# Token sums of the raw input in a seven-product FFN: 1/rms moved from the input to the finished blocks

**Trace summary.** One profiled execution on the slowest core, in us unless ns is written; L12 is line 12 of the kernel. 1 busy time (PEld: TensorE's weight loads), 2 busy tenths in 40 slices (PEclk: granted clock), 3 DMA queues, 4 the chain that ended last, 5 costly groups with the idle time before them and its releaser, 6 DMA issues.

```text
span 1787.3 us, 30000 instructions
## 1 busy us (share of the span) xinstructions
PE 1764.1 (99%) x12169; PEld 1717.7 (96%) x12169; DVE 1269.7 (71%) x1597; ACT 785.2 (44%) x1144; POOL 130.1 (7%) x258
## 2 busy tenths in 40 slices
PE   8999999999999999999999999999999999999998
PEld 8899999999999999999989989999999999999998
DVE  7873784586788875787787887877857945863764
ACT  5551552354487742344245245234334523541544
POOL 4000000000012110111101001100200000000000
PEclk9999999999999999999999999999999999999999
DMA  5223231322422253353444336346622322323222
GB/s 152 86 71 93 72 95 59 91 80 65 133 69 83 62 153 106 115 176 94 119 142 136 95 100 180 111 124 205 209 80 61 88 76 83 95 71 92 74 67 87
DMA packets 274288, 185.57 MB, mean 104 GB/s; under 512 B 8492, under 2 KB 261620, under 8 KB 273920
## 3 DMA queue, kind: packets, MB, share of 16 engines
q1 hardware_dynamic: 241136, 129.52, 25.4%
q0 software_dynamic: 10240, 35.86, 6.4%
q10 hardware_dynamic: 22800, 18.62, 3.2%
HBM read 161.43 MB, written 22.53 MB: 103 GB/s over the span
## 4 chain that ended last, share of the span: by engine, by line
PE 89%; DVE 6%; ACT 2%; issue 1%; DMA 0%; ACTq 0%; DVEq 0%
PE pu L755 57%; PE pn L822 12%; PE pu L822 12%; PE pn L1062 1%; PE pn L955 1%; PE pn L1085 1%; PE pn L1104 1%; PE pn L1079 1%; DVE w_lo L1863 1%; DVE x_full L1857 1%; ACT w_hi L1213 0%; PE pn L1051 0%; PE pu L1134 0%; PE pn L1116 0%; DVE squares L1857 0%
## 5 line engine op out<-in xcount | busy, mean ns | idle before, releaser
L755 PE MATMUL pu<-act_hi,w_hi 128*128 128x320 f32 x1940 | 452.1, 314 | 0.6 <-DVE xc L1857 0.4
L755 PE MATMUL pu<-act_lo,w_hi 128*128 128x320 f32 x1940 | 442.2, 309 | 0.0
L755 PE MATMUL pu<-act_hi,w_lo 128*128 128x320 f32 x1940 | 442.1, 309 | 0.0
L1863 DVE TENSOR_TENSOR w_lo<-w_raw,w_hi 128x1024 fp32r<-128x1024 f32 x168 | 205.5, 1223 | 212.6 <-ACT w_hi L1213 211.3
L755 PEld LDWEIGHTS pu<-act_hi,w_hi 128*128 128x128 f32 x1940 | 323.4, 188 | 13.7 <-issue 11.6
L755 PEld LDWEIGHTS pu<-act_lo,w_hi 128*128 128x128 f32 x1940 | 324.7, 188 | 0.9 <-DVE act_lo L1908 0.7
L755 PEld LDWEIGHTS pu<-act_hi,w_lo 128*128 128x128 f32 x1940 | 324.8, 188 | 0.0
L1213 ACT ACTIVATE w_hi<-w_raw 128x1024 fp32r<-128x1024 f32 x168 | 177.2, 1055 | 256.8 <-PE pu L755 239.5
L1702 ACT ACTIVATE lmat<-lmat 128x1024 f32<-128x1024 f32 x20 | 21.2, 1059 | 135.1 <-DVE lmat L2501 135.1
L755 PE MATMUL pu<-x_hi,w_hi 128*128 128x320 f32 x288 | 67.1, 315 | 5.3 <-DVE x_lo L1973 4.0
L822 PE MATMUL pu<-t_hi,s_hi 128*128 128x320 f32 x216 | 67.0, 310 | 2.6 <-DVE s_lo L2103 2.6
(11 more groups left out here) (433 smaller groups left out, 3664.9 us busy)
## 6 DMA issues: line engine op xcount, KB each, us to landing
w_raw<-in_w_in_dram SPq DMA_DIRECT2D x73, 512.0 KB, 3.9
w_raw<-in_ffn_w_up_dram SPq DMA_DIRECT2D x72, 256.0 KB, 3.5
xq<-in_ffn_w_up_dram SPq DMA_DIRECT2D x72, 256.0 KB, 4.0
w_raw<-in_ffn_w_down_dram SPq DMA_DIRECT2D x32, 512.0 KB, 3.9
da_rep<-e_spill POOLq DMA_DIRECT2D x20, 512.0 KB, 4.2
w_raw<-in_w_br_ssd_dram SPq DMA_DIRECT2D x16, 512.0 KB, 3.7
w_raw<-in_ffn_w_up_dram SPq DMA_DIRECT2D x15, 512.0 KB, 3.8
w_raw<-in_ffn_w_down_dram SPq DMA_DIRECT2D x16, 384.0 KB, 3.4
```

The source lines that it names most:

```text
L755: ins = pe.matmul(dst[:, h, :], w[:, side, c, :], a[:, k, h * HALF:(h + 1) * HALF], start=(at == 0), stop=(at == n - 1))
L1863: dve.tensor_tensor(w_lo[:, side, :, :], w_raw[:, side, :, :], w_hi[:, side, :, :].bitcast(F32), ALU.subtract).then_inc(s["w_lo_done"], 1)
```

**Old kernel.**

| | us |
|---|---|
| median of 3 runs | 1790.06 (1789.39 to 1790.55) |
| the profiled execution, its own time | 1789.18 |
| its span, first to last instruction | 1787.3 |
| TensorE busy in it | 1764.1 |
| VectorE busy | 1269.7 |
| ScalarE busy | 785.2 |

**Task.**

```python
D_MODEL, FFN_DIM, EPS = 1024, 2816, 1e-6
def _rmsnorm(x, g):
    inv = lax.rsqrt(jnp.mean(xf * xf, axis=-1, keepdims=True) + EPS)
    return (xf * inv).astype(x.dtype) * g
def _swiglu(x, w_up, w_down):
    gate, up = jnp.split(x @ w_up, 2, axis=-1)
    return (jax.nn.silu(gate) * up) @ w_down
...
    x = x + 0.5 * _swiglu(_rmsnorm(x, p['norm_ffn1_g']), p['ffn1_w_up'], p['ffn1_w_down'])
    mix, lcv, lh, scv, sh = _mixer(_rmsnorm(x, p['norm_mix_g']), lru_conv_buf, lru_h0, ssd_conv_buf, ssd_h0, p)
    x = x + mix
    x = x + 0.5 * _swiglu(_rmsnorm(x, p['norm_ffn2_g']), p['ffn2_w_up'], p['ffn2_w_down'])
```

**Patch.** The normalised input is not made any more. `x_hi` and `x_lo` stay the residual times the norm weight through all 22 tiles. ScalarE writes the same product, unrounded, into `x_full` (eight copies with a scale, right behind `rstd`), and the half sums are taken of it. `rstd` multiplies finished blocks instead: in a plain tile by `up_gate`, now for all four; in a pair by two new operations, one on the gate block in PSUM ahead of the tanh (`U_SCALED`) and one on `ff_a`. `normalise`, `cut_whole`, `whole_lo`, `scaled_gate`, `scaled_hidden` and their semaphores go. The half sums and their cuts stand elsewhere among the plain tiles.

```diff
-Q_PER, C_PER, SUM_PER, CUT_PER, U_PER = 7, 4, 3, 5, 2
+Q_PER, C_PER, SUM_PER, CUT_PER, U_PER = 7, 4, 3, 5, 3
...
-U_UP2, U_GATE2 = 1, 2
+U_UP2, U_GATE2, U_SCALED = 1, 2, 3
...
@@ TensorE: products, ffn @@
-                    if whole is not None and k % 2 == 0:
-                        pe.wait_ge(s["bn_lo"], whole + k // 2 + 1)
...
-                            unit(uu, ou, 2, 2, i, x_hi, x_lo, whole=4 * int(u != U_FFN1) if i == 2 else None)
-                            unit(uu + 1, ou + 1, 2, 2, i, x_hi, x_lo, read=i == 1)
+                            unit(uu, ou, 2, 2, i, x_hi, x_lo)
+                            unit(uu + 1, ou + 1, 2, 2, i, x_hi, x_lo)
...
@@ ScalarE: ffn @@
             def ffn(u, o, ci, n_norm, mid_hi, final):
+                f = int(final)
                 norm_rstd(n_norm, 1.0 / D_MODEL)
-                f = int(final)
+                for k in range(KT):
+                    if final and k == 0:
+                        act.wait_ge(s["out_ready"], o)
+                    act.activation(gained(k), resid[:, k, :], ACT.Copy,
+                                   scale=v(V_NF2 + k) if final else g1[:, k:k + 1]).then_inc(s["xf_a"], 1)
...
-                        for c in range(4):
-                            cut_whole(c)
-                        take(uu + 1, ou + 1, 2, 2, 1)
-                        up_hidden(1)
-                        take(uu, ou, 2, 2, 2)
-                        scaled_gate(2)
-                        cut_half_sums(*TN_ORDER[:2])
-                        take(uu + 1, ou + 1, 2, 2, 2)
-                        up_hidden(2)
-                        cut_half_sums(*TN_ORDER[2:])
+                        up_pair(1)
+                        cut_half_sums(*TN_ORDER)
+                        up_pair(2)
...
-                act.wait_ge(s["st_u"], U_PER * m + U_GATE2)
+                act.wait_ge(s["st_u"], U_PER * m + U_SCALED)
...
@@ VectorE: ffn @@
-                    def normalise(k0, k1):
-                        for k in range(k0, k1):
-                            gain = v(V_NF2 + k) if final else g1[:, k:k + 1]
-                            stt(normed(k, 1)[:, 0, :], resid[:, k, :], gain, rstd[:, :], ALU.mult, ALU.mult).then_inc(s["xf_v"], 1)
...
-                    def whole_lo(c):
-                        dve.wait_ge(s["bn_hi"], 4 * f + c + 1)
-                        dve.tensor_tensor(x_lo[:, 2 * c:2 * c + 2, :], normed(2 * c, 2),
-                                          x_hi[:, 2 * c:2 * c + 2, :].bitcast(F32), ALU.subtract).then_inc(s["bn_lo"], 1)
...
+                        half_sums(*TN_ORDER[:2])
+                        up_gate(1)
+                        half_sums(*TN_ORDER[2:])
+                        up_hidden(1)
+                        up_lo(1)
+                        up_gate(2)
+                        half_sums_lo(0, 1)
+                        up_hidden(2)
                         up_lo(2)
+                        half_sums_lo(2, 3)
                         add_blocks(run)
                         cut_s2(run)
-                        scaled_gate(3, False)
+                        up_gate(3, ahead=False)
                         cut_w1(run)
-                        half_sums_lo(1)
                         cut_s31(run)
-                        scaled_hidden(3, False)
-                        before = lambda: (up_lo(3), half_sums_lo(2), half_sums_lo(3))
+                        up_hidden(3, False)
+                        before, behind = lambda: up_lo(3), None
...
@@ VectorE: seven_out, seven_pair @@
                 seven_gate(m, tile)
+                dve.wait_ge(s["ff_s"], steps_before(tile) + 1)
+                dve.tensor_tensor(ff_a[:, :], ff_a[:, :], rstd[:, :], ALU.mult).then_inc(s["ff_s"], 1)
...
                 dve.tensor_tensor(g2, g2, ff_g[:, 0:HALF], ALU.add).then_inc(s["st_u"], 1)
+                dve.wait_ge(s["st_u"], U_PER * m + U_GATE2)
+                dve.tensor_tensor(one[:, :, 0:HALF], one[:, :, 0:HALF], halves(rstd[:, :]), ALU.mult).then_inc(s["st_u"], 1)
                 if not end:
                     cut_s31(m + 1)
```

More of the change, by code:

```diff
@@ L52 @@
 CUT_S2, CUT_W1, CUT_S31, CUT_S4, CUT_W22 = range(1, 6)
-U_UP2, U_GATE2 = 1, 2
-TN_ORDER, TN_LO = (0, 2, 1, 3), (0, 1, 2, 3)
-SCALED = tuple(f * sum(FFN_GROUPS) + k for f in range(2) for k in (2, 3))
+U_UP2, U_GATE2, U_SCALED = 1, 2, 3
+TN_ORDER = (0, 2, 1, 3)
 def steps_before(tile):
-    return 2 * (tile - sum(k < tile for k in SCALED))
+    part, k = divmod(tile, sum(FFN_GROUPS))
+    return part * (3 * sum(FFN_GROUPS) - PLAIN[0]) + (2 * k if k < PLAIN[0] else 3 * k - PLAIN[0])
 FFN_UNITS = sum(UP_UNITS) + 8 * len(FFN_GROUPS)
@@ L741, in open_out, with products @@
                     pe.wait_ge(s["out_free"], o - 1)
-            def products(dst, side, tiles, hi, lo, ready=None, amid=None, read=False, whole=None):
+            def products(dst, side, tiles, hi, lo, ready=None, amid=None):
                 n, at, ins = 3 * len(tiles), 0, None
                 for k, c in tiles:
-                    if whole is not None and k % 2 == 0:
-                        pe.wait_ge(s["bn_lo"], whole + k // 2 + 1)
                     for w, a in ((w_hi, hi), (w_lo, hi), (w_hi, lo)):
@@ L762, in products, with unit @@
                 ins.then_inc(s["out_ready"], 1)
-            def unit(ub, ob, per_u, per_o, i, hi, lo, nk=KT, ready=None, amid=None, read=False, whole=None):
+            def unit(ub, ob, per_u, per_o, i, hi, lo, nk=KT, ready=None, amid=None):
                 pe.wait_ge(s["w_lo_done"], i * per_u + (ub + 1))
                 open_out(i * per_o + ob)
-                products(out(ob), ub % 2, [(t, t) for t in range(nk)], hi, lo, ready, amid, read, whole)
+                products(out(ob), ub % 2, [(t, t) for t in range(nk)], hi, lo, ready, amid)
             def norm_sum(sq_end):
@@ L1295, in ffn @@
+                        cut_half_sums(*TN_ORDER)
+                        up_pair(2)
                         if not final:
                             first_rows()
+                        if not final:
+                            act.wait_ge(s["vec_mm"], 1)
                         cut_s2(run)
[L1298 to L1299 removed]
+                        act.wait_ge(s["out_ready"], ou + 2 * plain - 1)
+                        up_gate(plain - 1, False)
@@ L2133, in seven_lo, with seven_pair @@
                 dve.tensor_tensor(mid_lo[:, j, :], ff_h[:, :], mid_hi[:, j, :].bitcast(F32), ALU.subtract).then_inc(s["ff_lo"], 1)
-            def seven_pair(m, tile, j, mid_hi, mid_lo, end, ud, begin, before):
+            def seven_pair(m, tile, j, mid_hi, mid_lo, end, ud, begin, beside):
                 two, one = banks(m)
@@ L2140, in seven_pair @@
                 cut_s4(m)
-                if before:
-                    before()
+                if beside:
+                    beside[0]()
                 if not begin:
@@ L2145, in seven_pair @@
                 cut_w22(m)
+                if beside and beside[1]:
+                    beside[1]()
                 if end:
```

62 lines of the change are left out of this document (14 added, 48 removed).

**Forecast.** TensorE, busy 1764.1 of 1787.3 us, was taken as the bound. FFN 1's +2.29 and FFN 2's +2.21 made +4.5: 1789.18 became 1793.7 profiled, 1794.5 median; forecast range 1793 to 1796, whole range 1790.3 to 1798.

**After the run.** New time over old: 1.0018, so close to no change.

The changed kernel takes **1792.98 us** (median of 22 runs, 1791.45 to 1796.59) against 1789.92 (22 runs, 1787.64 to 1792.71): a ratio of 1.0018, 95% interval 1.0012 to 1.0024, so 3.1 us more. That is clear of the noise, as the interval leaves out 1, and by the median under the 0.2% that the prediction set as its bound, though the interval reaches over it. The profiled execution takes 1793.95 us, 4.8 more than the one of before, and its span is 1792.0. Two executions ran far slower than all others of their kernels: one of experiment 1 (2456.78 us at a granted clock of 0.655; the median given there includes it and is 1790.11 without it) and one of the kernel before (6137.54 us; left out of every number here).

A forecast was written before the change was run, and what follows sets the result against it.

The forecast's parts named there:

- the 0.2% that the prediction set as its bound: Whole kernel: 3.6 us, about what the measurement can tell from no change.
- the larger chance (0.55): Whole kernel: the chance given to a slower result; same had 0.40 and faster 0.05.
- the whole range: Whole kernel: from one or no clock fall, 1790.3 us, to half of the VectorE-bound case, 1798.
- the forecast's own: Whole kernel: range of the three-fall forecast, 1793 to 1796 us, chance 0.40.
- the rival with two falls: TensorE waits at the FFN heads: two clock falls, 1793.0 us; fewer falls than three had chance 0.36 together.
- Part 1, pairs: Seven-product pairs: VectorE round 12.27 us against TensorE's 12.30, no cost on TensorE; last act_lo 0 to 0.1 us.
- Part 2, unit 3: Third plain unit of each FFN: eight copies delay its weight cut, +3.28 us in FFN 1, +2.33 in FFN 2.
- Part 3, unit 5: Fifth plain unit: no wait for x_lo any more; +1.28 us left in FFN 1, 1365.33 against 1365.19 in FFN 2.
- Part 4, first pairs: Before each FFN's first pair: waits of 1.8 and 3.0 us; second product +1.13 in FFN 1, -0.48 in FFN 2.
- Part 5, the clock: TensorE waits at the FFN heads: three of four bring a clock fall, 1.53 us each; the 1.8 us wait none.
- the sum: Both FFNs: +2.29 us in FFN 1 and +2.21 in FFN 2, together +4.5, profiled execution 1793.7.
- The step from the profiled execution to the median: Whole kernel: the profile lies 0.9 us below the median, so 1793.7 becomes a median of 1794.5.

The follow-up runs named there:

- experiment 1: Against the changed kernel, ScalarE cuts the weights of the third plain unit first and makes the eight copies behind that cut; 1790.16 us.
- Experiments 1 to 3: Against the changed kernel: third plain unit's weight cut ahead of the copies, 1790.16 us; half sums spread out, 1788.88 us; both edits, 1781.12 us.
- experiment 3: Against the changed kernel, both edits: third plain unit's weight cut ahead of the eight copies, and half sums spread out; 1781.12 us, 0.9945 of the kernel before.
- The second trace: The changed kernel measured once more, without an edit, for a second trace; 1792.42 us (8 runs).
- experiment 6: Against the changed kernel, the two products with rstd in seven-product tiles cover 2 of 640 columns, so the output is wrong; 1792.36 us.

**Why the prediction came out as it did.**

The forecast was 1794.5, the time is 1793.0. The sign is right and the size half again too large, so that the time fell within 0.2% and not, as the larger chance (0.55) had it, beyond. It lies inside the whole range, 1790.3 to 1798, and at the very edge of the forecast's own, 1793 to 1796; the rival with two falls gave this very time.

- **Part 1, pairs: right but for the last `act_lo`.** Round 12.26 against 12.27 added up, no TensorE wait in a run, PSUM spacing 0.53 against 0.54. The last `act_lo` costs 0.2 us at the six-tile runs and not 0 to 0.1.
- **Part 2, unit 3: right.** 33.44 - 0.81 - 29.37 = 3.26 against 3.28; in FFN 2 the wait is 2.2 against 2.3.
- **Part 3, unit 5: right.** No wait is left there.
- **Part 4, first pairs: right.** Waits of 1.6 and 2.8 against 1.8 and 3.0. With its fall, FFN 1 up to the second pair is 2.29 longer (93.36 - 13.29 against 90.26 - 12.48), as the sum said. Experiments 1 to 3 show the two causes are one chain.
- **Part 5, the clock: this step failed.** "By these rows the first three bring one each, the fourth none." The price was right (8.85 against 7.32 is 1.53), the place too; but whether a fall comes is not fixed by the wait. A wait near 2 us brings a fall in some executions and none in others. By the table the changed kernel has, as an estimate, about 2.5 falls on the average and the kernel before 1.5, while I set three against one. The sum without the change in falls is 4.5 - 2 x 1.53 = 1.4; with one more fall it is 3.0, and 3.1 was measured. The granted clock says the same with no trace: its mean is 0.9971 changed (22 runs) and 0.9981 before (28 runs), and 0.0010 to 0.0011 of 1790 us is 1.8 to 2.0 us of full clock, where one fall takes 1.7 (granted 0.94, 0.50 and 0.70 in three windows of 2 us).
- **The step from the profiled execution to the median failed with it.** The 0.9 us by which the profile of before lay under its median was taken for an offset that stays. By the table, most of it (half a fall, 0.75) stood for a fall that this execution happened not to have, and the waits that bring it go with the change.
- **The profiled execution's +4.8 against +4.5 is partly chance.** FFN 1 gives the 2.29, but FFN 2's head only 0.5 for want of the fall at unit 3; the later start (0.8) and the stretch from FFN 1's second pair to the mixer's end (1.7, mostly the wait for `fs_tok`) stand in for it, the last down units add 0.2, and a shorter tail takes 0.8 back. The second trace is the clean test of the FFN 2 head: from the transposes of the mixer's end to the second pair it needs 136.10 us against 134.06, so +2.04 where 2.21 was said.

So the waits removed (4.0 + 2.6 us and a fall) were real, and the change gave all of it back in the same two heads: eight copies put ahead of a weight cut, and four cuts and two `t_lo` put ahead of others. With the copies behind that cut and the half sums spread out, as in experiment 3, the same idea makes the kernel 0.55% faster than before, some 9 us.

**What to carry to other kernels.**

When work moves to an engine that has time to spare, look at what it is queued in front of: eight copies on an engine busy 44% of the time made 5.4 us of waits, and one place later, with the half sums spread out too, they made none before unit 3. Edits on one chain are not to be judged singly: 2.8 and 4.1 us apart were 11.9 together, so add up the chain behind a repair before calling it small. And a profile is one draw of the clock: give each TensorE wait of about 2 us a share of a fall and not a whole one or none, on both sides of the comparison, and read the clocks of all the runs for their mean number.

**What was new about the hardware.**

A wait of TensorE and the fall of its clock behind it are tied, but not one to one. In the heads of these FFNs, waits of 2.8 us and more brought a fall each time (11 of 11), 1.6 never (0 of 5), and 1.9 to 2.2 in six of ten; the changed kernel itself had its 2.2 us wait before unit 3 once with a fall and once without. The mixer's 2.2 for `fs_tok` in the first trace brought none either. Transposes of the identity in the wait, 0.12 us each, kept the clock up (unit 3 of FFN 1 needed 7.32 us and not 8.85 behind them), and two rows of them were worth 3.5 us with the weights as late as before. In one execution (experiment 6) a fall lasted longer, and unit 3 took 10.09 us and not 8.85.
